# Raising a stage's semaphores from one engine instead of four, and a shorter reciprocal square root

### What does this kernel compute?

```python
def rms_norm(x, w):
    xf = x.astype(jnp.float32)
    y = xf * lax.rsqrt(jnp.mean(xf * xf, axis=-1, keepdims=True) + RMS_EPS)
    return (y * w.astype(jnp.float32)).astype(x.dtype)
...
def reference(...):
    x = first_block(x, ...)
    return second_block(x, ...)
...
def second_block(x, ...):
    h = x
    for l in range(DEPTH):
        xn = rmsnorm(h, norm1_g[l])
        h = h + token_mixers(xn, ...)
        h = h + peer(rmsnorm(h, norm2_g[l]), ...)
    return rmsnorm(h, final_g)
```

### What does the change do?

`credit` raises all semaphores of the new stage from GpSimd. `refined_rsqrt` folds the factor of -0.5 into the first operation, which no longer is waited for before the reciprocal (the two read different tiles), and its last two operations become one.

```diff
     def credit(self):
 
-        engines = (self.nc.sync, self.nc.scalar, self.nc.vector, self.nc.tensor)
-        for n, sem in enumerate(self.used):
-            engines[n % len(engines)].sem_inc(sem, 1)
+        for sem in self.used:
+            self.nc.gpsimd.sem_inc(sem, 1)
         self.begin()
...
 def refined_rsqrt(chain, dve, out, root, square_sum, tmp, scale):
 
-    chain(dve.tensor_scalar(square_sum, square_sum, scale, EPS, ALU.mult, ALU.add))
+    chain.add(dve.tensor_scalar(square_sum, square_sum, -0.5 * scale, -0.5 * EPS, ALU.mult, ALU.add))
     chain(dve.reciprocal(out, root))
     chain(dve.tensor_tensor(tmp, out, out, ALU.mult))
     chain(dve.tensor_tensor(tmp, tmp, square_sum, ALU.mult))
-    chain(dve.tensor_scalar(tmp, tmp, -0.5, 1.5, ALU.mult, ALU.add))
-    chain(dve.tensor_tensor(out, out, tmp, ALU.mult))
+    chain(dve.scalar_tensor_tensor(out=out, in0=tmp, scalar=1.5, in1=out, op0=ALU.add, op1=ALU.mult))
```

### Where does the old version spend its time?

How to read it: one execution, slowest core, us unless ns; L and a number is a source line. 1 busy time by engine, 2 the same in 40 slices (tenths; PEclk the granted TensorE clock), 3 DMA queues, 4 the chain that set the end, 5 groups by cost and what they waited for, 6 DMA issues and landing times.

```text
span 2171.1 us, 36338 instructions
## 1 busy us (share of the span) xinstructions
PE 2065.2 (95%) x11175; PEld 1813.0 (84%) x11175; DVE 1705.5 (79%) x3357; ACT 1047.9 (48%) x2126; POOL 508.7 (23%) x481
## 2 busy tenths in 40 slices
PE   6997888979999998999899999999999999999997
PEld 5886788867888877889799999999998888888886
DVE  3776555677877855799889999999988888888887
ACT  4454322523322323334488888888853333333333
POOL 2000044500000000325333333333353222222221
PEclk9999999989999999999999999999999999999999
DMA  6643100504325315314399999999899999999995
GB/s 138 90 66 40 20 2 0 156 13 115 95 70 134 86 42 178 90 47 152 123 325 309 336 341 343 340 342 324 297 344 369 331 337 333 333 336 334 336 332 213
DMA packets 296197, 445.78 MB, mean 205 GB/s; under 512 B 84628, under 2 KB 222004, under 8 KB 295732
## 3 DMA queue, kind: packets, MB, share of 16 engines
q1 hardware_dynamic: 239492, 273.26, 43.2%
q0 software_dynamic: 41472, 151.01, 18.8%
q10 hardware_dynamic: 15152, 20.51, 2.6%
HBM read 398.05 MB, written 46.14 MB: 205 GB/s over the span
## 4 chain that ended last, share of the span: by engine, by line
PE 49%; DVE 1%; issue 0%; ACT 0%; DVEq 0%; ACTq 0%
PE bank L2269 24%; PE bank L2252 18%; PE bank L2233 4%; PE bank L2241 2%; DVE u_spread L2463 0%; DVE row_slot L2329 0%; DVE v_residual L2453 0%; DVE u_lo L2307 0%; DVEq L2103 0%; ACT u_spread L2570 0%; DVE u_lo L2421 0%; ACT u_hi L2484 0%; DVE u_two L2424 0%; DVE v_h L2403 0%; DVE v_stat L133 0%
## 5 line engine op out<-in xcount | busy, mean ns | idle before, releaser
L2269 PE MATMUL bank<-u_hi,u_one 128*128 128x512 f32 x768 | 303.6, 395 | 2.5 <-DVE u_two L2424 2.5
L2269 PE MATMUL bank<-u_hi,u_two 128*128 128x512 f32 x768 | 301.5, 393 | 0.0
L2269 PE MATMUL bank<-u_lo,u_one 128*128 128x512 f32 x768 | 298.6, 389 | 0.0
L2507 ACT ACTIVATE u_hi<-xh 128x1024 fp32r<-128x1024 f32 x128 | 135.7, 1060 | 337.1 <-PE bank L2269 336.5
L2252 PE MATMUL bank<-xt_hi,u_hi 128*128 128x352 f32 x832 | 277.3, 333 | 0.0
L2252 PE MATMUL bank<-xt_hi,u_lo 128*128 128x352 f32 x832 | 268.5, 323 | 0.0
L2252 PE MATMUL bank<-xt_lo,u_hi 128*128 128x352 f32 x832 | 268.5, 323 | 0.0
L1998 POOL DMA_INDIRECT row_slot<-in_peer_v_dram,row_index x128 | 142.3, 1111 | 380.0 <-DVE row_x L2432 365.4
L1998 POOL DMA_INDIRECT row_slot<-in_peer_u_dram,row_index x118 | 150.8, 1278 | 339.5 <-DVE row_slot L2329 318.5
L2421 DVE TENSOR_TENSOR u_lo<-xh,u_hi 128x1024 fp32r<-128x1024 f32 x128 | 156.9, 1226 | 83.6 <-ACT u_hi L2507 83.6
L1517 PE MATMUL bank<-xt_hi,x_whi 128*128 128x512 f32 x448 | 177.8, 397 | 1.7 <-DVE xt_lo L181 0.9
(11 more groups left out here) (466 smaller groups left out, 4768.1 us busy)
## 6 DMA issues: line engine op xcount, KB each, us to landing
xh<-in_peer_v_dram SPq DMA_DIRECT2D x128, 512.0 KB, 5.4
x_raw<-in_w_in_dram SPq DMA_DIRECT2D x56, 512.0 KB, 7.0
xh<-in_peer_u_dram SPq DMA_DIRECT2D x52, 512.0 KB, 7.2
v_residual<-in_peer_u_dram SPq DMA_DIRECT2D x52, 512.0 KB, 7.7
acts<-xh ACTq DMA_DIRECT2D x102, 192.0 KB, 4.9
weights<-u_spread SPq DMA_DIRECT2D x32, 512.0 KB, 12.0
v_gg<-weights SPq DMA_DIRECT2D x128, 128.0 KB, 5.2
p_raw<-in_w_in_dram SPq DMA_DIRECT2D x12, 1024.0 KB, 10.3
```

The lines of the kernel that those rows point to most:

```text
L2269: mm = pe.matmul(k.ps[q][:, :], h[b][:, t * P:(t + 1) * P], w[b][:, f], start=start and h is hhi and w is vhi, stop=stop and h is hlo, ski ...
L2507: act.activation(vhi[b], v_raw[u], ACT.Copy).then_inc(v["vhi_done"][b], 1)
```

### How fast was the old version?

| | before |
|---|---|
| median of 3 runs (lowest to highest) | 2173.03 us (2171.27 to 2177.1) |
| the profiled execution: own time, span | 2172.86 us, 2171.1 us |
| TensorE matmul busy | 2065.2 us (95%) |
| VectorE busy | 1705.5 us (79%) |
| ScalarE busy | 1047.9 us (48%) |
| GpSimd busy | 508.7 us (23%) |
| granted TensorE clock, mean | 0.983 |

### What was expected?

Tensor matmuls bound most of the kernel, but the change acts in the seams: 6 us lost there, 3 us gained by the square root, so 2176 us, lowered to 2174.5 us for possibly cheaper GpSimd raises; range 2167 to 2182.

### Did it help?

The kernel needs nearly the same time, 0.30% more.

| | before | after |
|---|---|---|
| median (lowest to highest), 7 runs each | 2173.3 us (2171.27 to 2177.1) | 2181.07 us (2178.54 to 2182.49) |
| ratio after to before, 95% interval | | 1.0030 (1.0018 to 1.0042) |
| the profiled execution: own time, span | 2172.86 us, 2171.1 us | 2178.54 us, 2176.8 us |
| TensorE matmul busy | 2065.2 us | 2062.7 us |
| VectorE busy | 1705.5 us | 1703.6 us |

The change made the kernel slower by about 0.3%, while in the profiled executions every engine is busy for no longer than before. The added time is standstill.

A forecast was written before the change was run, and what follows sets the result against it.

The forecast's parts named there:

- likeliest case: Whole kernel: 2174.5 us, no change within 0.3%, set below the 2176 us by SyncE's price; same had chance 0.66.
- the count on one engine times that engine's spacing: Seams between two barriers: TensorE's 62 raises cost about 9 us of standstill; 262 in series on GpSimd take 15 us.
- the price of one raise on GpSimd: Seams: estimated at SyncE's 0.057 us spacing, so the seams grow by 6 us; break-even at 0.035 us.
- side case: Seams: at 0.085 us a raise on GpSimd, the time would be about 2183 us.
- The lean to the cheap side: Seams: GpSimd may be cheaper than SyncE's price, so 2174.5 us was put likeliest instead of 2176 us.
- the square root's saving: Square root step: about 0.33 us saved per call, nine of ten calls on the path, 3 us gained.

### Why the forecast of about 2174.5 us had the right mechanism and one wrong price

The measured time was 2181.07 us, 1.0030 times that of before (1.0018 to 1.0042), inside the range of 2167 to 2182 us, 0.9 us from its upper end, and 6.6 us above the likeliest case.

**The main cause.** Between two stages the kernel has two barriers, and the raises of the new stage's semaphores lie between them, so no engine can start the new stage's work meanwhile. This stretch, from the end of one block to the release of the second barrier, is called a seam here. With the 262 raises on GpSimd alone the six seams last 21.9 us in place of 11.4 us. That standstill is the slowdown: with the raises moved alone, and the square root left as it was, the kernel took 1.0047 times as long as before (1.0032 to 1.0061, or 10.2 us), and its seams were 10.6 us longer.

**Right: the seam is priced by the count on one engine times that engine's spacing.** The forecast took the standstill of a seam as the raises of the engine that finishes last, times the time from one start to the next. Dealt to four engines, the raises closed when TensorE had started its 62, 0.15 us apart at the last seam. In series on one engine, 262 count. With the raises alone moved to SyncE, 0.063 us apart on average, the seams were 6.3 us longer and the kernel 4.8 us slower by the ratio (2.4 to 7.4); moved to GpSimd, 0.080 us apart on average, 10.6 and 10.2 us. Apart from the raises themselves the seams last nearly the same on both, 1.7 and 1.5 us in all, so GpSimd's own role in the barrier isn't what costs.

**Wrong: the price of one raise on GpSimd.** The forecast took SyncE's 0.057 us as an estimate, since no row of before has GpSimd raising in a series; that gave 2176 us. It then leaned towards a still lower price, which gave the likeliest case. GpSimd starts its raises between 0.078 us (38 raises from 0.8 to 3.7 us) and 0.084 us apart. By SyncE's spacing the seams were to grow by 6 us; they grew by 10.5 us. The forecast's own side case, 0.085 us a raise and about 2183 us, was near what came. The lean to the cheap side, 1.5 us, had no row behind it. That the time fell inside the range is due to the width of the range on the dear side, and not to the estimate.

**Mis-sized: the square root's saving.** Each call of the shortened reciprocal square root became shorter by 0.34 us (from 1.21 to 0.87 us at the norm that opens the second block's mixers), as forecast. But the forecast had nine of ten calls on the path, 3 us in all. In the stage that ends the first block, which has five calls, four only bring VectorE sooner to its waits for ScalarE's sums of squares, which grew from 13.6 to 14.8 us in the run with the shorter root alone. The stage became shorter by only 0.3 to 0.4 us (75.1 us in that run and 75.2 us with the full change, against 75.5 us in all three kernels with the old root). From the last matmul's start to the end of the last block it is 12.2 us with the new root in both runs that have it and 12.7 us in all three that have the old one: 0.5 us for the last two calls. With at most 0.34 us for each of the three calls that open a stage, that makes at most 0.4 + 0.5 + 1.0 = 1.9 us. With both sizes put right, the saving at its most, the sum nearly comes out: 2173.3 + 10.5 - 1.9 = 2181.9 us, against 2181.07 us measured.

**What stays open.** The times don't confirm this saving. The shorter root alone measured 0.9993 (0.9978 to 1.0009), and the full change against the raises alone 1.0030 against 1.0047, with intervals that overlap. Outside the seams the three profiled executions with the old root last 2158.6 to 2159.8 us, the two with the new one 2154.9 us (the full change) and 2153.7 us (the root alone), 3.7 to 6.1 us less. That is more than the root can give, and part of it is scatter between executions: those two lie 2.5 and 5.3 us below the medians of their kernels. Why a stage scatters wasn't tried, so a saving anywhere between 0 and 1.9 us stays open.

### What carries over to other kernels?

Work between two barriers is paid by all engines at once, so price it by the engine that finishes last: its count times its spacing from start to start, read from first and last start and not from the recorded duration (17 ns for a raise on SyncE and on GpSimd alike, which started them 0.06 and 0.08 us apart here). Gathering such work on the engine with the least to do made it longer here, since that engine can't begin before the others arrive. And a shortened operation counts only up to the next wait for another engine: look at the last item of its loop, not at the first.

### What did the runs show of the hardware that wasn't expected?

**TensorE's clock behind a seam.** Ahead of the attention stage TensorE stands idle from its last product to the first transposes. Windows of 3 us from there, in the kernel before and then after (stretch and length in us; busy us and count of PE, PEld, DVE, ACT and POOL; granted TensorE clock; DMA share; GB/s):

```profile
172.00:175.00 3.00, 1.94 (x16) 1.73 (x16) 1.35 (x10) 2.34 (x2) 1.18 (x2) 1.00 0.00 0
```

```profile
173.40:176.40 3.00, 2.85 (x14) 2.88 (x15) 1.33 (x10) 2.34 (x2) 1.17 (x2) 0.50 0.00 0
```

Before, after 3.09 us of idle time, TensorE does the 16 transposes at the full clock, 2.4 GHz, and one takes 272 ns at the median. After, with 3.94 us of idle time, they fall into a stretch at half of it, 1.2 GHz, and one takes 417 ns. The run with the shorter root alone (3.09 us idle) shows 1.00 over such a window, those with the raises alone on GpSimd (3.94 us) and on SyncE (3.99 us) show 0.62 and 0.55. The half clock comes in the kernel before as well, only later: from about 177.3 to 184.2 us. After, it stands from 173.3 to 176.7 us and again from 180.2 to 187.0 us. So the longer seam goes with an earlier fall and more time at the half clock; that the idle time is its cause wasn't tried by itself. What it costs can't be told from these runs: the attention block lasts 106.9 us (before) and 105.5 us (the root alone) where the transposes have the full clock, and 106.5, 106.9 and 106.5 us (after, raises on GpSimd, raises on SyncE) where they don't.

**A VectorE operation held by one of GpSimd.** At the end GpSimd multiplies one tile by the last norm's weights while VectorE scales another. Rows of both engines' timelines in the kernel before:

```profile
2159.70 2.34 POOL L2223 TENSOR_TENSOR u_spread<-u_spread,row_slot 128x1024 f32<-128x1024 f32 x1 [21.38 <-ACT u_spread L2563]
...
2159.92 3.20 DVE L2463 SCALAR_TENSOR_TENSOR u_spread<-v_residual,v_stat,row_slot 128x1024 f32<-128x1024 f32 x1
```

and after:

```profile
2165.80 1.29 DVE L2461 SCALAR_TENSOR_TENSOR u_spread<-v_residual,v_stat,row_slot 128x1024 f32<-128x1024 f32 x1
...
2165.88 3.40 POOL L2221 TENSOR_TENSOR u_spread<-u_spread,row_slot 128x1024 f32<-128x1024 f32 x1 [21.35 <-ACT u_spread L2561]
...
2167.23 2.08 DVE L128 TENSOR_SCALAR v_stat<-v_stat 128x2 f32<-128x2 f32 x1
```

Before, GpSimd starts first, and VectorE's operation takes 3.20 us, ending some 1.1 us behind GpSimd's. After, VectorE starts first by 0.08 us and takes 1.29 us, and it is GpSimd's operation that is stretched, from 2.34 to 3.40 us; VectorE's next one, on two columns, then takes 2.08 us in place of 0.16 us, until GpSimd is done. Both runs with the shorter root have this order, the three with the old root the other. The Trainium skill, in "SBUF — State Buffer", section "SBUF: two separate sides", says that VectorE and GpSimd share one pair of ports; where VectorE's operation reads two tiles in SBUF and GpSimd's reads SBUF too, as here, whichever starts first holds the pair for the whole instruction while the other blocks. The order of the first two operations agrees with that in both traces (the one that starts second is stretched by 1.1 to 1.9 us). That the two-column operation too is held by the ports is argued, not shown: no run here took GpSimd's operation away.
